# Finer dependences, another start-up order and scheduling slack in a planned GLA and short-convolution layer

**Profile.** One profiled execution on the slowest core, in us unless ns is written; L12 is line 12 of the kernel. 1 busy time (PEld: TensorE's weight loads), 2 busy tenths in 40 slices (PEclk: granted clock), 3 DMA queues, 4 the chain that ended last, 5 costly groups with the idle time before them and its releaser, 6 DMA issues.

```text
span 348.0 us, 6264 instructions; the slowest of 8 cores (344.0 to 348.0 us)
## 1 busy us (share of the span) xinstructions
PE 308.0 (88%) x1911; PEld 158.7 (46%) x1946; DVE 228.1 (66%) x358; ACT 193.6 (56%) x412; POOL 123.5 (35%) x125
## 2 busy tenths in 40 slices
PE   0379999996976999998999999999999999999970
PEld 0363555542444464554543444555534445554450
DVE  7346147865399774779994663789967533877652
ACT  4407474656337844856735944947529546564273
POOL 1990003341226034155362732145304323234083
PEclk9999999999999899999999999999999999999996
DMA  6999999996233223758440215512301111014124
GB/s 164 185 161 162 164 198 198 215 210 206 63 93 98 90 94 76 221 173 241 139 121 3 91 60 185 179 51 73 95 28 60 62 60 61 0 63 136 62 84 158
DMA packets 21056, 41.65 MB, mean 120 GB/s; under 512 B 1944, under 2 KB 10784, under 8 KB 20640
## 3 DMA queue, kind: packets, MB, share of 16 engines
q1 hardware_dynamic: 16704, 31.55, 28.3%
q0 software_dynamic: 4320, 9.70, 18.3%
HBM read 40.00 MB, written 10.95 MB: 146 GB/s over the span
## 4 chain that ended last, share of the span: by engine, by line
PE 77%; DVE 8%; issue 5%; ACT 2%; POOL 2%; DMA 2%; another core or an unknown queue 1%; ACTq 1%; DVEq 0%; POOLq 0%
PE ps L577 40%; PE ps L587 16%; PE ps L742 8%; DMA cbf<-cb 2%; DVE hT L555 2%; PE ps L553 2%; PE ps L891 1%; POOL w_in_bf L519 1%; DVE X L1042 1%; PE ps L573 1%; PE ps L809 1%; PE ps L765 1%; PE ps L673 1%; PE ps L757 1%; PE ps L802 1%
## 5 line engine op out<-in xcount | busy, mean ns | idle before, releaser
L577 PE MATMUL ps<-hT,w_in_bf 128*128 128x512 bf16 x729 | 172.0, 381 | 2.7 <-DVE mixG L818 1.2
L577 PEld LDWEIGHTS ps<-hT,w_in_bf 128*128 128x128 bf16 x752 | 71.6, 98 | 81.8 <-issue 4.7
L601 POOL TENSOR_TENSOR X<-X,fg_sb 128x1024 f32<-128x1024 f32 x16 | 39.1, 2448 | 63.8 <-ACT xs L532 47.7
L532 ACT ACTIVATE xs<-X 128x1024 bf16<-128x1024 f32 x33 | 34.8, 1054 | 39.2 <-DVE X L596 19.3
L587 PE MATMUL ps<-w_out_bf,mixC 128*128 128x512 bf16 (+1 forms) x135 | 35.9, 367 | 0.4 <-DVE mixC L860 0.3
L587 PE MATMUL ps<-w_out_bf,mixG 128*128 128x512 bf16 (+1 forms) x129 | 32.2, 366 | 3.1 <-DMA w_out_bf<-w_out_l 2.8
L564 ACT ACTIVATE f<-ps 128x512 f32<-128x512 f32 (+1 forms) x34 | 19.7, 581 | 26.2 <-PE ps L577 23.4
L596 DVE TENSOR_TENSOR X<-ps,X 128x512 f32<-128x512 f32 x32 | 21.4, 684 | 17.2 <-PE ps L587 17.0
L742 PE MATMUL ps<-w_v_bf,hT 128*128 128x512 bf16 x125 | 29.6, 379 | 1.5 <-DVE hT L555 1.3
L842 POOL TENSOR_SCALAR f<-hp,prm_sb 128x512 f32<-128x512 f32 x13 | 9.0, 695 | 53.5 <-DVE hp L836 26.8
L555 DVE TENSOR_TENSOR hT<-ps,prm_sb 128x1024 bf16<-128x1024 bf16 x16 | 19.5, 1222 | 10.9 <-PE ps L553 7.9
(11 more groups left out here) (169 smaller groups left out, 472.0 us busy)
## 6 DMA issues: line engine op xcount, KB each, us to landing
X<-x_all SPq DMA_DIRECT2D x34, 512.0 KB, 4.5
y<-X SPq DMA_DIRECT2D x15, 512.0 KB, 2.6
w_in_bf<-w_in_l POOLq DMA_DIRECT2D x24, 256.0 KB, 25.3
w_out_bf<-w_out_l POOLq DMA_DIRECT2D x2, 1024.0 KB, 55.7
X<-gla_in SPq DMA_DIRECT2D x8, 256.0 KB, 4.4
gla_s<-X SPq DMA_DIRECT2D x8, 256.0 KB, 3.6
w_v_bf<-w_v_l POOLq DMA_DIRECT2D x1, 1024.0 KB, 18.5
y<-X SPq DMA_DIRECT2D x3, 256.0 KB, 3.1
```

The lines of the kernel that those rows point to most:

```text
L532: op("act", lambda e: e.activation(out=junk.t[:], in_=src.t[:], func=AF.Square, accum_out=st.t[:, 0:1]), 1.15, [src.r], [junk.r, st.r], ke ...
L577: op("pe", lambda e: [e.matmul(out=bank.t[:], lhsT=w_in_bf[:, c, kc, :], rhs=hT.t[:, kc, :], start=(kc == 0), stop=(kc == KC - 1)) for kc ...
L601: op("pool", lambda e: e.tensor_tensor(out=xb.t[:], in0=xb.t[:], in1=fgb.t[:], op=ALU.mult), 2.4, [xb.r, fgb.r], [xb.r], key + 2, fill)
```

**Old kernel.**

- time, median of 3 (lowest to highest): 349.65 us (349.25 to 350.0)
- profiled execution: time, span: 349.71 us, 348.0 us
- cores: 344.0 to 348.0 us, granted clock 0.981 to 0.992
- TensorE busy (PE): 308.0 us, 88% of the span
- VectorE (DVE), ScalarE (ACT), GpSimd (POOL) busy: 228.1, 193.6, 123.5 us
- PE busy in 0 to 25 us: 8.5 us
- PE busy in 30 to 90, 90 to 160 us: 56.05 of 60, 62.70 of 70 us
- PE busy in 160 to 300, 300 to 335, 335 to 348 us: 138.5 of 140, 34.84 of 35, 2.41 of 13 us
- DMA busy share in 0 to 10, 10 to 30, 30 to 90, 90 to 160 us: 0.70, about 1.0, 0.95, 0.40

**Task.**

```python
def mixer_layer(x, S0, conv0, norm_gain, w_in, w_gk_up, b_gk, gla_norm_gain, conv_w, w_out):
    h = rmsnorm(x, norm_gain)                                # D_MODEL 1024
    proj = jnp.einsum('bld,dn->bln', h, w_in)                # 3600 columns
    q, k, v, g_gla, gk_lr, u, b_gate, c_gate, g_conv = jnp.split(proj, SPLIT_IDX, axis=-1)
    gk = jax.nn.log_sigmoid(gk_lr @ w_gk_up + b_gk) / GATE_NORMALIZER
    o, S_new = gla_chunked(q, k, v, gk, S0)   # S_t = diag(a_t) S_(t-1) + k_t^T v_t; 4 heads, dk 64, dv 128
    o = rmsnorm(o, gla_norm_gain) * jax.nn.silu(g_gla)
    hp = jnp.concatenate([conv0, c_gate * u], axis=1)
    yc = b_gate * sum(conv_w[j] * hp[:, j:j + L] for j in range(3)) * jax.nn.silu(g_conv)
    return x + jnp.concatenate([o, yc], -1) @ w_out, S_new, hp[:, -2:]
...
# prompts start from zero states, samples from given ones; a final rmsnorm follows
```

**Change tried.** A resource that is one region of a buffer now starts from the slot's events as they were when the buffer was first used, and not from what other regions of the same buffer have left there since. The bf16 identity is no longer loaded by GpSimd with a cast: the float32 identity comes first on SyncE's queue, and VectorE casts it. All weight loads but the low-rank gate's are held until the second x tile has landed; before, one was. The second clear of `qp` and that of `kz` get an earliest time of 16 and 17 us in the plan. The plan adds 0.6 us to the finish of any other engine's operation that TensorE depends on, once past 25 us. The x tiles of items 1 to 3 are begun 4 us later in the plan, and the sample piece 10 us later.

```diff
@@ -69,6 +69,7 @@
         self.events = {}
         self.dsem = None
         self.dcnt = 0
+        self.soft = 0.0
 
 
 class _Buf:
@@ -79,6 +80,7 @@
         self.users = 0
         self.done = 0
         self.end = 0.0
+        self.base = None
 
     @property
     def t(self):
@@ -123,6 +125,7 @@
     BEGIN = {"pe": 1.0, "act": 1.0, "dve": 1.2, "pool": 1.5, "sp": 1.0}
     RATE = 300e3
     DMA_LAT = 2.0
+    MARGIN = 0.6
 
     def __init__(self, nc, es):
         self.nc = nc
@@ -134,14 +137,15 @@
         self.ops = []
         self.out_events = []
 
-    def add(self, alts, reads=(), writes=(), key=0.0, bytes=0, n=1, out=False, fill=False, rel=0.0, after=()):
+    def add(self, alts, reads=(), writes=(), key=0.0, bytes=0, n=1, out=False, fill=False, rel=0.0, after=(), soft=0.0):
         o = _Op()
         o.alts = alts
         o.reads, o.writes, o.key = list(reads), list(writes), key
         o.bytes, o.n, o.out, o.fill = bytes, n, out, fill
         o.deps, o.succ, o.fin, o.start, o.eng = set(), [], None, None, None
         o.seq = len(self.ops)
-        o.ready = o.rel = rel
+        o.rel = rel
+        o.ready = max(rel, soft)
         o.after = list(after)
         o.ev = None
         o.bufs = []
@@ -244,7 +248,7 @@
                     b.slot.free_at = b.end
             for q in o.succ:
                 q.left -= 1
-                q.ready = max(q.ready, o.fin)
+                q.ready = max(q.ready, o.fin + (self.MARGIN if "pe" in q.alts and n != "pe" and o.fin > 25.0 else 0.0))
                 if q.left == 0:
                     offer(q)
             order.append(o)
@@ -265,7 +269,12 @@
                         break
             for x in o.reads + o.writes:
                 if x.r is None:
-                    x.r = dict(x.buf.slot.events) if x.buf is not None else {}
+                    if x.buf is None:
+                        x.r = {}
+                    else:
+                        if x.buf.base is None:
+                            x.buf.base = dict(x.buf.slot.events)
+                        x.r = dict(x.buf.base)
             for r in o.reads:
                 if r.w is not None:
                     deps.append(r.w)
@@ -470,19 +479,19 @@
 
         KB = 1024
 
-        def op(eng, fn, dur, reads, writes, key, fill=False):
-            return P.add({eng: (fn, dur)}, reads, writes, key, fill=fill)
+        def op(eng, fn, dur, reads, writes, key, fill=False, soft=0.0):
+            return P.add({eng: (fn, dur)}, reads, writes, key, fill=fill, soft=soft)
 
         def any_op(alts, reads, writes, key, fill=False):
             return P.add(alts, reads, writes, key, fill=fill)
 
         def load_const():
-            dma("pool", lambda e: e.dma_start(out=cbf.t[:, 0:128], in_=cb_d[:, 0:128]), cbf.slot, [], [R_id], -3, 64 * KB)
+            dma("sp", lambda e: e.dma_start(out=idf.t[:], in_=idf_d), idf.slot, [], [idf.r], -1, 64 * KB)
+            op("dve", lambda e: e.tensor_copy(out=ident, in_=idf.t[:]), 0.16, [idf.r], [R_id], -1)
             dma("sp", lambda e: e.dma_start(out=prm.t[:], in_=prm_d), prm.slot, [], [prm.r], 0.2, 20 * KB)
             cb2 = _Slot(cbf.t, "cb2")
             dma("pool", lambda e: e.dma_start(out=cbf.t[:, 128:CBW], in_=cb_d[:, 128:CBW]), cb2, [], [R_cb], 1, 320 * KB)
             dma("sp", lambda e: e.dma_start(out=fgb.t[:], in_=fg_d), fgb.slot, [], [fgb.r], 70, 512 * KB, rel=55.0)
-            dma("sp", lambda e: e.dma_start(out=idf.t[:], in_=idf_d), idf.slot, [], [idf.r], 60, 64 * KB, rel=30.0)
             warm = one("warm", [128, 2], F32, 2)
             op("dve", lambda e: e.memset(warm.t[:, 0:1], 1.0), 0.1, [], [warm.R[0]], -2)
             op("act", lambda e: e.activation(out=warm.t[:, 1:2], in_=warm.t[:, 0:1], func=AF.Exp), 1.5, [warm.R[0]], [warm.R[1]], -2)
@@ -490,10 +499,10 @@
             op("dve", lambda e: e.memset(rmp.t[:], 1.0), 0.5, [], [rmp.r], 0)
             op("dve", lambda e: e.memset(rmp.t[:, 0:512:128], 0.0), 0.1, [], [rmp.r], 0)
             op("dve", lambda e: e.memset(carry.t[:], 0.0), 0.1, [], carry.R, 0)
-            for s in QP.slots:
-                QP.inits.append(op("dve", lambda e, s=s: e.memset(s.t[:], 0.0), 0.91, [], [_Res()], 1))
+            for s, s.soft in zip(QP.slots, (0.0, 16.0)):
+                QP.inits.append(op("dve", lambda e, s=s: e.memset(s.t[:], 0.0), 0.91, [], [_Res()], 1, soft=s.soft))
             for s in KZ.slots:
-                KZ.inits.append(op("dve", lambda e, s=s: e.memset(s.t[:], 0.0), 1.76, [], [_Res()], 6))
+                KZ.inits.append(op("dve", lambda e, s=s: e.memset(s.t[:], 0.0), 1.76, [], [_Res()], 6, soft=17.0))
             op("dve", lambda e: e.memset(rms.t[:], 1.0), 0.17, [], [rms.r], 20)
             op("dve", lambda e: e.memset(rms.t[:, 0:128:LS], 0.0), 0.1, [], [rms.r], 20)
             for b in (qps, kTs, kzs, mgs, mcs):
@@ -503,18 +512,18 @@
             seq = ["lr", C_G, C_G + 1, C_K, C_K + 1, C_Q, C_Q + 1, "v", C_G + 2, C_G + 3] + list(range(C_CONV, NCH)) + ["o0", "o1"]
             for k, c in enumerate(seq):
                 key = 0.5 if k == 0 else 2 + 1.7 * k
-                hold = x_ops[1:2] if k == 1 else ()
+                hold = x_ops[1:2] if k else ()
                 if c == "lr":
                     dma("pool", lambda e: e.dma_start(out=w_lr_bf[:].rearrange("p k n -> p (k n)"), in_=w_lr_d), B_wlr.slot,
                         [], [B_wlr.r], key, 128 * KB, cost=0.65)
                 elif c == "v":
                     dma("pool", lambda e: e.dma_start(out=w_v_bf[:], in_=w_v_d.rearrange("p (k n) -> p k n", k=KC)), B_wv.slot,
-                        [], [B_wv.r], key, 2048 * KB, cost=0.65)
+                        [], [B_wv.r], key, 2048 * KB, cost=0.65, after=hold)
                 elif c in ("o0", "o1"):
                     hf = int(c[1])
                     dma("pool", lambda e, hf=hf: e.dma_start(out=w_out_bf[:, hf, :, :],
                                                              in_=w_out_d[:, hf, :].rearrange("p (k n) -> p k n", k=KC)),
-                        B_wout[hf].slot, [], [B_wout[hf].r], key, 2048 * KB, cost=0.65)
+                        B_wout[hf].slot, [], [B_wout[hf].r], key, 2048 * KB, cost=0.65, after=hold)
                 else:
                     dma("pool", lambda e, c=c: e.dma_start(out=w_in_bf[:, c, :, :].rearrange("p k n -> p (k n)"), in_=w_in_d[:, c, :]),
                         B_win[c].slot, [], [B_win[c].r], key, 512 * KB, cost=0.65, after=hold)
@@ -651,7 +660,7 @@
 
         def item_x(i, base):
             r0 = i * 512
-            kx = base - 24
+            kx = base - 20
             hT = HT.new(4)
             for t in range(4):
                 xb = x_load(r0 + t * 128, kx - 14 + 2 * t if i else 0.1 * t, kx - 14 + 2 * t if i else 0.0)
@@ -1085,7 +1094,7 @@
         load_weights()
         for i in range(4):
             item(i, 12.0 + 74.0 * i, i == 3, hT0 if i == 0 else item_x(i, 12.0 + 74.0 * i))
-        sample(60.0)
+        sample(70.0)
 
         P.schedule()
         for o in P.order:
```

**Predicted.** TensorE was taken to bound the kernel, busy 308.0 of 348.0 us, so only its idle time could pay. The terms -5.5 +2.5 -3.0 gave about -6 us: 343.7 us predicted, range 338.5 to 348.5.

**After the run.** The kernel now needs 1.5% less time.

The changed kernel takes 344.5 us (median of 4 runs, 343.25 to 344.75) where the one before took 349.8 us beside it: a ratio of 0.9846, 95% interval 0.9805 to 0.9887. It is 5.3 us faster, and the forecast was 343.7 us. One of the four runs before, at 398.5 us, fell into a slower state that one die of the chip shows at times (without it the median is 349.65 us), and the ratios here leave such runs out.

A forecast was written before the change was run, and what follows sets the result against it.

The forecast's parts named there:

- the start was to pay 5 to 6 us: First 25 us: last x tile prepared near 18.5 to 19.5 us, 5 to 6 us gained; entered as -5.5 us.
- The wait before the output weights: Out-projection near 85 us, already waiting 2.8 us: TensorE, arriving 5 us earlier, waits perhaps 3 us more; entered as +2.5 us.
- The term for the middle: Between 90 and 160 us: slack on edges and later x tiles recover some of 7.3 us idle, say 3 us.

**Why the prediction was right in sum and wrong in its terms.**

The forecast was 343.7 us and the time 344.5 us, from 349.8 us. That the sum came out was luck. It was put together as 5.5 us won at the start, 2.5 us given back before the output weights, and 3 us won by the slack and the later x tiles; the runs showed nothing won by the start, and the whole gain from the later x tiles.

**The main cause of the 5.3 us is the later load of the x tiles of items 1 to 3.** With that one line alone on the kernel before, the ratio was 0.976 (0.969 to 0.983; 345.8 us, on a chip on which the kernel before took 353.7 us), no smaller a gain than the full change's 0.985 (0.981 to 0.989). With that line alone taken out of the changed kernel all was lost: 350.6 us, ratio 1.004. With only the tiles' loads put back and their preparation left later, it was lost too: ratio 0.999. All six kernels measured with the later loads gained, by 0.8 to 2.4%; none of the four others did.

The table gives the means of the eight cores of one profiled execution of each kernel: when TensorE starts the out-projection of item 0, when the second half of the output weights has landed, how long TensorE idles before and within that out-projection until then, how long it idles between 90 and 160 us, and when its last matmul ends, all in us. The executions come from several chips, on which the kernel before took 348.9 to 353.7 us, so differences of a microsecond between rows are not safe.

| kernel | ratio | out-projection starts | weights landed | idle there | idle 90 to 160 | TensorE ends |
|---|---|---|---|---|---|---|
| before | 1 | 79.2 | 82.6 | 0.6 | 6.9 | 334.9 |
| new start and finer regions alone | 1.001 | 76.9 | 84.2 | 5.2 | 6.3 | 336.8 |
| full change, x tiles and sample put back | 1.001 | 77.9 | 85.1 | 5.6 | 4.2 | 337.1 |
| full change, x tiles put back | 1.004 | 76.0 | 82.2 | 3.5 | 4.9 | 334.6 |
| full change, only the tiles' loads put back | 0.999 | 77.1 | 84.5 | 4.8 | 4.3 | 339.0 |
| full change | 0.985 | 76.1 | 81.1 | 2.2 | 1.9 | 329.8 |
| later x tiles alone | 0.976 | 79.6 | 80.8 | 0.3 | 2.1 | 329.4 |
| later x tiles and sample alone | 0.991 | 79.5 | 79.0 | 0 | 3.9 | 331.8 |
| full change without slack | 0.992 | 76.3 | 81.2 | 2.3 | 4.0 | 331.8 |
| full change, sample put back | 0.986 | 76.0 | 80.9 | 1.9 | 1.8 | 327.8 |
| full change, gain's load later | 0.983 | 75.9 | 81.2 | 2.3 | 1.4 | 327.9 |

**The step that failed: the start was to pay 5 to 6 us.** In the full change it moved the out-projection of item 0 forward by 3.1 us; by itself it moved the time by nothing. Two things were wrong.

- Its size. I took the work from the last normalisation factor to the matmul as 3 us and left the factor itself where it was, at 15.1 us. But the constant load that no longer waited went out at 2.3 us beside the x tiles, the identity went ahead of them, and the weights were still held until a tile had landed: their first load went out at 9.8 us, where before, behind the false wait, it went out at 9.3 us. ScalarE began its first tile at 7.2 us instead of 5.1, and the last factor came at 16.7 us. The clear of a buffer that was put off to 16 us in the plan ran at 20.2 us, between the last tile's transposes and their evacuation. That the freed load is what slowed the tiles was not tried by itself.
- What it meets. I had the weight stream start about 1 us sooner. It started 0.5 us later, and the last load of the output weights was issued at 26.7 us instead of 24.4 as the mean of the cores, so with the start alone these weights landed at 84.2 us instead of 82.6. TensorE began the out-projection 2.3 us sooner and idled 4.5 us longer there (5.2 against 0.6 us); the kernel took 351.1 us beside 350.0 us, ratio 1.001. With both later starts (tiles and sample) in place as well, the new start and regions still added nothing: 0.992 with them and 0.991 without.

**The wait before the output weights was seen, and its price was not.** I gave it 3 us more. On the core that set the time it grew from 2.8 to 3.9 us (as the mean of the cores from 0.6 to 2.2 us), but TensorE's granted clock over the 5.1 us behind it was 0.50, its lower level of 1.2 GHz, and 14 matmuls took 5.7 us that took 3.0 us on a core that had hardly waited. So on that core the wait cost about 6.6 us, not 3.9. On the other four cores that waited 2.7 to 4.1 us the same 14 matmuls took 4.6 to 5.7 us. In the kernel before, behind the wait of 2.8 us, they took 3.0 us: the price is not read from the length of the wait alone. The Trainium skill, "TensorE: Matmul & The Clock Gate", section "What's actually happening", says that a gate lets the array run at 1.2 or 2.4 GHz by how busy it has been of late; the trace agrees, with 1.00 before the wait and 0.50 behind it. The cores gained unequally in step with that wait: cores 0 and 7, with under 1 us of that wait after the change, fell by 8.3 and 9.2 us, core 2, with 3.9 us of it, by 4.3 us.

**The term for the middle was too small, and rested on the wrong part.** I allowed 3 us of the 7.3 us idle between 90 and 160 us; 5.2 us went. Before, TensorE waited 2.9 us at 113 us for VectorE to finish the sample's keys, and the granted clock was 0.63 in the 4.6 us behind. I first held the sample's later start for the reason, since it is the sample's operation that waits. It isn't: with the sample alone put back the kernel took 343.7 us, and that wait was 0.6 us on its slowest core. When the tiles' loads are issued earlier, the engines do a different order of work behind it, and TensorE meets VectorE late in one place or another: on the slowest core 2.9 us for the keys in one plan, 2.85 us for a mask at 149 us in another.

The loads act in two ways, and the table shows how much of each. One is the order of work, seen as idle time between 90 and 160 us. The other is the landing of the output weights, seen as idle time in the out-projection. With the one line alone on the kernel before, TensorE ended 5.5 us sooner; its idle time between 90 and 160 us fell by 4.8 us and that in the out-projection by 0.3 us, though the weights landed 1.8 us sooner. So there nearly all of the gain is order. In the changed kernel, which comes to the weights earlier, both count: with only the tiles' loads put back TensorE idled 2.6 us more in the out-projection and 2.4 us more between 90 and 160 us, and ended 9.1 us later. The Trainium skill, "DMA: Bandwidth & Descriptors", section "SWDGE vs HWDGE vs iDMA", says that loads issued by GpSimd and by SyncE feed different queues of a DMA engine, which takes turns between them; that early tile loads hold back the weight stream fits it, but no run here separates the queues. Why the order comes out better with the later loads stays open: only one delay, 4 us, was tried, and another could give a worse order.

**The slack helped only together with the later loads.** With it set to 0 the changed kernel took 347.1 us, ratio 0.992 against 0.985. Without it TensorE had waits for VectorE of 1.3 us for an x tile and of 1.6 and 1.7 us for a mask and a mixer output, 4.6 us together where the full change has 2.7 us. With tiles and sample both at the old times it was worth nothing: 350.9 us with the slack and 351.1 us without, a ratio of 1.001 both times. And the one line alone, without slack, gained as much as the full change. So the slack is no gain of its own; it mends some waits of one order of work.

Delaying the gain's 512 KB load to spare the output weights gave a ratio of 0.983 (0.979 to 0.986), not to be told from the full change, and its slowest core still waited 3.9 us. In that kernel all five tile loads of that time go ahead of the gain's load, and in the changed kernel only three, so their place in that queue is not the cause. Whether the finer regions do anything by themselves was not tried; together with the new start they did not move the time.

**What to carry to other kernels.**

An idle stretch at the start is worth only as much as the next arrival allows: ask what lands next, when, whether the change moves that landing too, and whether the freed time just becomes a wait there. In a kernel whose order comes from a planner, price each part by undoing it alone, since the operation that waits need not belong to the part that caused the wait. And price a wait of TensorE with the matmuls behind it, against a core that did not wait, and on every core: the same wait may slow them on one core and not on the next.

**What the runs showed that I had not expected.**

A wait of 1.9 us before the out-projection left the granted clock at 1.00 in the 3.2 us behind it, in the kernel with the new start alone, while the wait of 4.4 us that followed there left it at 0.66 over 5 us, and one of 2.9 us in the kernel before left it at 0.63 over 4.6 us on its slowest core. On two other cores of that execution the same wait of 2.9 us left it at 1.00 over 4.6 us.

From 26 to 41 us in the kernel before, with hardly any load but the weights, the DMA engines were full (share 1.04) at 163 GB/s; with x tiles beside the weights they moved 195 GB/s from 41 to 62 us at a share of 1.07. The profile counts a weight load at its bf16 size, 256 KB for a chunk of `w_in` that is 512 KB of float32 in memory. So a sum of bytes as the profile counts them is a poor clock for a landing.

Cores of one execution differ by more than the whole change: 335.8 to 342.5 us after it. The three shortest (335.8, 337.1 and 338.2 us) are the three that waited 0.5 us or less before the output weights; the other five waited 2.7 to 4.1 us.
